# One list of 64-slot expert tiles with rows picked by matmul, in the MoE part of a hybrid decoder step

## The chip, the core and the metric

The kernel runs on one core of a Trainium2 chip. TensorE (PE in the profile) multiplies into PSUM banks; VectorE (DVE), ScalarE (ACT) and GpSimd (POOL) do the rest; SyncE (SP) issues most DMAs. Engines run side by side and wait for each other by semaphores. The metric is the device time of one execution in microseconds, lower is better. All data is float32.

## What is computed

One layer of a decoder for 304 tokens: 16 learned meta tokens, 256 prompt tokens and 8 x 4 sample tokens, 1024 wide. A mixer (a convolution branch and a gated-delta branch) adds to `h`; then a mixture of experts does. The change touches the second alone:

```python
def moe(xn, w_router, b_router, w_up, b_up, w_down, b_down):
    logits = (xf @ w_router + b_router)
    top_v, top_i = lax.top_k(logits, TOP_K)          # 4 of 32 experts for each token
    gates = jax.nn.softmax(top_v, axis=-1)
    ...
    def expert_block(args):                          # rows of one expert
        hmid = xblk @ w_up[e] + b_up[e]              # 1024 -> 2048
        hg = jnp.minimum(hmid[:, :D_FF], SWIGLU_LIMIT)
        hl = jnp.clip(hmid[:, D_FF:], -SWIGLU_LIMIT, SWIGLU_LIMIT)
        act = hg * jax.nn.sigmoid(SWIGLU_ALPHA * hg) * (hl + 1.0)
        return act @ w_down[e] + b_down[e]           # 1024 -> 1024
    ...
    # each token: the sum of its 4 experts' rows, weighted by its gates
h = h + moe(rmsnorm(h, norm_ffn), ...)
y_prompt = rmsnorm(hp, norm_final)[:, N_META:]       # meta rows are dropped
```

Up weights are 8 MB and down weights 4 MB for each expert.

## The kernel before

The mixer takes the first 640 us or so and is the same in both kernels. After it the router works: VectorE finds each token's four experts and its gates, PE counts with triangular matmuls which place the token has among those of its expert (L913 to L916), and VectorE turns this into a slot number (L1514 to L1540).

Experts are worked in blocks of 64 slots. Each of the 32 experts has one block, numbered like the expert. An expert with more than 64 tokens gets extra blocks behind those (up to 18, in a loop of `If`s), and its weights are loaded again for them. GpSimd scatters the token numbers into a table in HBM by 12 indirect DMAs (L564), reads the table back (L570), and for each block gathers the tokens' rows from a copy of `xn2` in HBM by an indirect DMA (`gather`, L575 to L586). The rows lie as two halves of 512 columns on partitions 0 to 63 and 64 to 127.

For each block PE (`expert`, L920) transposes the gathered rows `xg` (L923), puts the up bias into banks 1 and 2 by matmuls over two rows (L929), multiplies with the 8 chunks of the up weights (L935: four matmuls a chunk, alternately into the upper and lower 64 partitions; the profile shows each as two records), starts bank 4 with the down bias (L941), transposes the activations (L945), and multiplies with the 8 chunks of down weights (L951, two matmuls a chunk). ScalarE copies transposed tiles back (L1145, L1149), takes the sigmoid (L1147) and stores `y` to HBM (L1152). VectorE clamps and multiplies (L1562 to L1568) and empties the down bank (L1572). When all is done GpSimd gathers each token's four rows of `y` (L605), VectorE adds them weighted to `h`, and the last norm follows.

Weights are loaded by SyncE: `load_up` (L369) 1 MB, `load_down` (L372) 0.5 MB. There is one SBUF buffer for each chunk `k` of up (`wup[k]`) and down (`wdn[k]`). `load_block` (L390) issues for a block, in this order: up 0 to 7, each after PE's semaphore `up_used` says that the buffer's chunk was used by the block before; the two bias loads; down 0 to 7, each after `down_used`. SyncE runs its stream in order, so a wait holds everything behind it.

Of the kernel before, what the change touches and what calls it, by code (L numbers as in the profile page):

```python
# [20 lines left out]
P = 128  # L21
D = 1024
# [17 lines left out]
SLOTS = 64  # L40
XB = 18
NBLK = NE + XB
# [54 lines left out]
def build(nc, a):  # L97
    ctx = ExitStack()
    with ctx:
# [7 lines left out]
        xn2_d = nc.dram_tensor("xn2_d", (T, D), F32, kind="Internal").ap()  # L107
        tok_d = nc.dram_tensor("tok_d", (SLOTS, NBLK), I32, kind="Internal").ap()
        y_d = nc.dram_tensor("y_d", (NBLK * SLOTS, D), F32, kind="Internal").ap()

# [31 lines left out]
        half_col = small(1)  # L142
# [12 lines left out]
        iota_e = small(32)  # L155
        tokid = small(3, I32)
        tokt = small(NBLK, I32)
        info_i = small(1 + XB, I32)
        idxcol = small(1, I32)
# [5 lines left out]
        dli = small(12, I32).rearrange("p (c n) -> p c n", c=3)  # L165
        yli = small(12, I32).rearrange("p (c n) -> p c n", c=3)
        zero_i = small(NBLK, I32)
# [25 lines left out]
        def heads(u, R):  # L193
# [26 lines left out]
        ohm = temps[:, 512:896].rearrange("p (c r n) -> p c r n", c=3, r=TOPK)  # L220
        rt = [temps[:, 1024 + 96 * i:1120 + 96 * i].rearrange("p (c n) -> p c n", c=3) for i in range(9)]
        cnt, nbx, xs, ci = (temps[:, 2048 + 32 * i:2080 + 32 * i] for i in range(4))
        cs = [temps[:, 2304 + 32 * i:2336 + 32 * i] for i in range(2)]
        ixf = temps[:, 2400:2424].rearrange("p (c n) -> p c n", c=3)
        self_ = temps[:, 2432:2444].rearrange("p (c n) -> p c n", c=3)
        xio = temps[0:1, 2448:2448 + XB]
        info = temps[0:1, 2480:2480 + 1 + XB]
        bx = [temps[0:1, 2560 + 576 * i:3136 + 576 * i].rearrange("p (x e) -> p x e", x=XB) for i in range(3)]

        xg = qflat[:, 0:512]  # L230
        xgT = qflat[:, 512:1024].rearrange("p (c a n) -> p c a n", c=4, a=2)
        hg = qflat[:, 1024:1536]
        sg = qflat[:, 1536:2048]
        hl = qflat[:, 2048:2560]
        hgl = qflat[:, 2560:3072]
        act_h = qflat[:, 3072:3584]
        actT = qflat[:, 3584:4096].rearrange("p (c a n) -> p c a n", c=4, a=2)
        ysb = qflat[:, 4096:4608]
        brow = qflat[0:2, 4608:6144].rearrange("p (a n) -> p a n", a=3)
        halves = qflat[0:2, 6144:6272]  # L240
# [16 lines left out]
            y_mm_done y_mm_evac wout_in o_mm_done h_ready hrstd_ready xn2_ready xn2_stored xn2t_done  # L257
            xn2t_evac lg_done gsub_ready gexp_ready mask_ready pos_done idx_ready dl_ready yl_ready
            zero_in scattered tok_in tok_ready norms_in bias_in bias_used up_used down_used xg_in
            xgt_done xgt_ready hg_ready sg_ready act_ready actt_done actt_ready y_ready y_stored  # L260
            fsq_ready frstd_ready final_ready out_done sampleconf_out idx_copied conv_chain
            expert_chain""".split()
# [11 lines left out]
        b_up_v = a["b_up"][0].rearrange("e (a f n) -> f e a n", a=2, f=2)  # L274
        b_dn_v = a["b_down"][0].rearrange("e (f n) -> f e n", f=2)
# [13 lines left out]
        def _(sp):  # L289
# [84 lines left out]
            def load_bias(e):  # L374
                sp.dma_start(brow[:, 0:2, :], b_up_v[:, e, :, :]).then_inc(s["bias_in"], 16)
                sp.dma_start(brow[:, 2, :], b_dn_v[:, e, :]).then_inc(s["bias_in"], 16)


# [3 lines left out]
            load_bias(0)  # L382
# [37 lines left out]
        def _(pool):  # L420
# [15 lines left out]
            for v, c in ((c_eps, EPS), (c_one, 1.0), (c_epsq, P * EPS), (zero_i, 0)):  # L436
                nc.gpsimd.memset(v, c)
            nc.gpsimd.iota(tokid, pattern=[[128, 3]], base=0, channel_multiplier=1)
            then(nc.gpsimd.iota(iota_e, pattern=[[1, NE]], base=0, channel_multiplier=0,
                                allow_small_or_imprecise_dtypes=True))  # L440
            nc.gpsimd.tensor_scalar(half_col, tokid[:, 0:1], 64.0, None, ALU.is_ge)
# [4 lines left out]
            for lev in range(LEVELS):  # L446
# [17 lines left out]
            pool.dma_start(tok_d, zero_i[0:SLOTS, :]).then_inc(s["zero_in"], 16)  # L464

# [3 lines left out]
            pool.dma_start(y_d[NE * SLOTS:NBLK * SLOTS, :].rearrange("(p a) n -> p a n", p=P),  # L469
                           zs[:, 0:4, :].rearrange("p k n -> p (k n)")[:, 0:D].unsqueeze(1).to_broadcast((P, XB // 2, D))  # L470
# [86 lines left out]
            pool.wait_ge(s["xn2_ready"], 3)  # L557
            for c in range(3):
                pool.dma_start(xn2_d[128 * c:128 * c + ROWS[c], :], xn2[0:ROWS[c], c, :]).then_inc(s["xn2_stored"], 16)
            pool.wait_ge(s["zero_in"], 16)  # L560
            pool.wait_ge(s["dl_ready"], 1)
            for c in range(3):
                for r in range(TOPK):
                    pool.indirect_dma_start(  # L564
                        out=tok_d.rearrange("a (b c) -> (a b) c", c=1),
                        out_offset=bass.IndirectOffsetOnAxis(ap=dli[0:ROWS[c], c, r:r + 1].bitcast(U32), axis=0),
                        in_=tokid[0:ROWS[c], c:c + 1], in_offset=None).then_inc(s["scattered"], 16)
            pool.wait_ge(s["scattered"], 16 * 3 * TOPK)
            for f in range(2):
                pool.dma_start(tokt[64 * f:64 * f + 64, :], tok_d).then_inc(s["tok_in"], 16)  # L570
            pool.wait_ge(s["tok_ready"], 1)
            pool.wait_ge(s["xn2_stored"], 48)
            xn2_halves = xn2_d.rearrange("t (f n) -> (t f) n", f=2)

            def gather(b):  # L575

                if not first(b):
                    pool.wait_ge(s["xgt_done"], b)
                nc.gpsimd.tensor_copy(idxcol, tokt[:, bass.ds(b, 1)]).then_inc(s["idx_copied"], 1)  # L579
                pool.wait_ge(s["idx_copied"], b + 1)  # L580

                nc.gpsimd.tensor_tensor(wait_scratch, c_one, c_one, ALU.mult)
# [6 lines left out]
            with pool.Fori(1, NE) as b:  # L589
                gather(b)  # L590
            pool.wait_ge(s["idx_ready"], 1)
            nx = pool.value_load(info_i[0:1, 0:1], min_val=0, max_val=XB)
            with pool.Fori(0, XB) as x:
                with pool.If(x < nx):
                    gather(x + NE)
# [1029 lines left out]
```

## Time and profile before

| | us |
|---|---|
| median of 3 runs | 1876.53 (1875.14 to 1877.32) |
| span of the profiled execution | 1867.0 |
| what lies around the span, to the median | 9.5 |
| first PE work of block 0 | at 741.7 |
| end of the last down matmul | at 1824.65 |
| PE busy | 1574.5 (84%) |

The span is from the first to the last instruction of one profiled execution. Times in the rows further down are microseconds from its start. "Busy" merges instructions that overlap. The granted clock of PE is in shares of 2.4 GHz: 1.00 is that, 0.50 is 1.2 GHz.

### The profile page before, as it was taken

The numbers are of one execution on the slowest core, as the hardware profiler recorded it, in microseconds if no ns is written. First come the engines' busy times: TensorE is split into PE (matmuls) and PEld (weight loads), VectorE is DVE, ScalarE is ACT, GpSimd is POOL, SyncE is SP. The second block draws the span as 40 slices with busy tenths as digits, with TensorE's granted clock in tenths as the row PEclk, the third lists the DMA queues.
The fourth block names the chain that finished last, engine by engine and source line by source line (L and its number), as shares of the span: only waits on it lengthen the run. The fifth ranks groups of instructions, "written<-read, shape, count | busy, mean of one in ns | idle before, by whom it ended". The sixth has DMA issues, their size and how long they took to land.

```text
span 1867.0 us, 20282 instructions
## 1 busy us (share of the span) xinstructions
PE 1574.5 (84%) x6674; PEld 784.2 (42%) x6674; DVE 506.6 (27%) x1045; ACT 218.9 (12%) x452; POOL 238.3 (13%) x315
## 2 busy tenths in 40 slices
PE   5999999887897982989898988888988889898780
PEld 4677777576794541323222222222322222222220
DVE  2899361744415223010101010101010100111014
ACT  2111413211102020000000000000000000000002
POOL 2018102032205303000000000000000000000002
PEclk9999999998957985898989898999989998998885
DMA  8986564160002560999999999999999999999954
GB/s 146 227 159 108 109 132 107 20 190 0 1 1 90 165 245 12 361 418 418 418 417 418 406 420 414 420 417 405 416 420 415 400 416 405 417 419 418 376 240 138
DMA packets 181104, 519.19 MB, mean 278 GB/s; under 512 B 15602, under 2 KB 97570, under 8 KB 146188
## 3 DMA queue, kind: packets, MB, share of 16 engines
q1 hardware_dynamic: 168159, 484.37, 70.5%
q0 software_dynamic: 7472, 25.48, 3.9%
q10 hardware_dynamic: 5440, 8.92, 1.3%
q8 instruction: 19, 0.31, 0.1%
q14 instruction: 14, 0.11, 0.0%
HBM read 497.33 MB, written 22.23 MB: 278 GB/s over the span
## 4 chain that ended last, share of the span: by engine, by line
PE 47%; DMA 11%; issue 5%; DVE 5%; ACT 2%; ACTq 1%; POOL 1%; SPq 0%; POOLq 0%; DVEq 0%
PE bank L935 25%; DMA qkv<-in_b_down 10%; PE bank L951 8%; PE bank L886 2%; PE bank L929 2%; PE bank L874 2%; PE bank L814 1%; ACTq L1152 1%; PE bank L945 1%; PE bank L858 1%; PE bank L941 1%; DVE qkv L1568 1%; DVE qkv L1565 1%; DVE qkv L1563 1%; DVE qkv L1572 1%
## 5 line engine op out<-in xcount | busy, mean ns | idle before, releaser
L935 PE MATMUL bank<-arena,qkv 128*64 128x512 f32 x2176 | 503.1, 623 | 13.2 <-ACT qkv L1145 13.2
L935 PEld LDWEIGHTS bank<-arena,qkv 128*64 128x64 f32 x2176 | 159.2, 143 | 359.9 <-issue 327.2
L951 PE MATMUL bank<-arena,qkv 128*64 128x512 f32 x1088 | 287.0, 688 | 23.3 <-ACT qkv L1149 23.3
L653 PE MATMUL bank<-arena 128*128 128x304 f32 x1024 | 264.8, 421 | 3.7 <-DMA arena<-in_w_in 2.7
L653 PEld LDWEIGHTS bank<-arena 128*128 128x128 f32 x1024 | 195.2, 191 | 72.0 <-issue 5.5
L1562 DVE TENSOR_SCALAR qkv<-bank 128x512 f32<-128x512 f32 x34 | 23.5, 692 | 622.3 <-PE bank L935 622.3
L951 PEld LDWEIGHTS bank<-arena,qkv 128*64 128x64 f32 x1088 | 85.4, 157 | 205.6 <-issue 171.7
L579 POOL COPY misc<-misc 128x1 int32 (+1 forms) x34 | 6.2, 183 | 960.7 <-PE bank L923 958.9
L1239 DVE SCALAR_TENSOR_TENSOR acc<-arena,pcol,acc x240 | 126.3, 608 | 0.1
L1572 DVE COPY qkv<-bank 128x512 f32<-128x512 f32 x34 | 23.5, 692 | 346.2 <-PE bank L951 346.2
L929 PE MATMUL bank<-qkv 2*128 2x512 f32 x136 | 76.3, 684 | 32.8 <-DMA qkv<-in_b_down 32.8
L1147 ACT ACTIVATE qkv<-qkv 128x512 f32<-128x512 f32 x34 | 21.5, 631 | 559.3 <-DVE qkv L1562 559.3
L945 PE MATMUL bank<-ident,qkv 128*128 128x128 f32 x136 | 29.2, 352 | 64.0 <-DVE qkv L1568 64.0
L1145 ACT ACTIVATE qkv<-bank 128x512 f32<-128x512 f32 x34 | 20.3, 597 | 406.1 <-issue 367.9
L945 PEld LDWEIGHTS bank<-ident,qkv 128*128 128x128 f32 x136 | 18.7, 174 | 92.1 <-DVE qkv L1568 92.1
L923 PE MATMUL bank<-ident,qkv 128*128 128x128 f32 x136 | 22.7, 291 | 32.0 <-DMA qkv<-xn_d,misc 32.0
L929 PEld LDWEIGHTS bank<-qkv 2*128 2x128 f32 x136 | 24.1, 196 | 58.3 <-DMA qkv<-in_b_down 37.0
L785 PE MATMUL bank<-arena,temps 128*128 128x128 f32 (+1 forms) x240 | 34.4, 299 | 14.2 <-POOL temps L534 8.0
L874 PE MATMUL bank<-qkv,arena 128*128 128x304 f32 x128 | 36.8, 443 | 10.1 <-DVE qkv L1443 10.1
L886 PE MATMUL bank<-arena,gate 128*128 128x512 f32 (+1 forms) x96 | 43.3, 612 | 1.7 <-issue 1.7
L1239 DVE SCALAR_TENSOR_TENSOR qkv<-arena,pcol,qkv 128x272 f32 (+3 forms) x144 | 42.4, 372 | 0.0
L923 PEld LDWEIGHTS bank<-ident,qkv 128*128 128x128 f32 x136 | 14.5, 143 | 58.8 <-issue 58.8
(308 smaller groups left out, 1337.9 us busy)
## 6 DMA issues: line engine op xcount, KB each, us to landing
arena<-in_w_up SPq DMA_DIRECT2D x272, 1024.0 KB, 10.4
arena<-in_w_down SPq DMA_DIRECT2D x272, 512.0 KB, 11.9
arena<-in_w_in SPq DMA_DIRECT2D x64, 512.0 KB, 10.3
y_d<-qkv ACTq DMA_DIRECT2D x68, 128.0 KB, 6.1
y_d<-zs POOLq DMA_DIRECT2D x1, 4608.0 KB, 21.3
arena<-in_w_conf_out SPq DMA_DIRECT2D x8, 512.0 KB, 5.0
arena<-in_state_dn_S SPq DMA_DIRECT2D x8, 512.0 KB, 7.2
arena<-in_w_dn_out SPq DMA_DIRECT2D x1, 4096.0 KB, 17.1
```

The costliest lines, as they stand in the source:

```text
L653: last = mm(bank[2 * (j % 2) + f][:, 0:T], wring[:, j, k, P * f:P * (f + 1)], rhs[:, k, :], start=(k == 0), stop=(k == KC - 1))
L785: last = mm(bank[g][0:R, R * (h % 4):R * (h % 4 + 1)], um[0:R, h, :], xt[0:R, h, :], start=True, stop=True)
L874: last = mm(bank[m % 2][:, 0:T], proj[:, k, P * m:P * (m + 1)], qkv[:, k, :], start=(k == 0), stop=(k == KC - 1))
L886: last = mm(bk[0:ROWS[c], :], gate[:, k, tile_tokens(c)], wout[:, k, HALF * f:HALF * (f + 1)], start=(k == 0), stop=(k == KC - 1))
L923: last = nc.tensor.transpose(bank[0][:, P * q:P * (q + 1)], xg[:, P * q:P * (q + 1)], ident[:])
L929: mm(bank[1 + v][:], halves, brow[:, v, :], start=True, stop=False, skip_group_check=True)
L935: last = mm(bank[1 + v][64 * f:64 * f + 64, :], xgT[:, k % 4, k // 4, :], wup[k][:, D * v + HALF * f:D * v + HALF * (f + 1)], start=False, ...
L945: last = nc.tensor.transpose(bank[3][:, P * q:P * (q + 1)], act_h[:, P * q:P * (q + 1)], ident[:])
L951: last = mm(bank[4][64 * f:64 * f + 64, :], actT[:, k % 4, k // 4, :], wdn[k][:, HALF * f:HALF * (f + 1)], start=False, stop=(k == KC - 1) ...
L1239: last = stt(out, src(tap), weight(tap), out, ALU.mult, ALU.add)
L1562: v.tensor_scalar(hg, bank[1][:], 7.0, None, ALU.min).then_inc(s["hg_ready"], 1)
L1572: v.tensor_copy(ysb, bank[4][:]).then_inc(s["y_ready"], 1)
```

## The change

- Slots: one list of 64-slot tiles sorted by expert. An expert with more tokens has consecutive tiles. Meta tokens take no slot (their output is dropped). The list's length (32 to 49) and the expert of each tile are made on VectorE (`etab`, `info_i`) and read into registers.
- Loads: each expert's weights once. A load waits for the last tile of the expert before (`used`).
- Rows: no table and no gathers through HBM. For each tile VectorE compares every token's four slots with the tile's 64 (`match`), GpSimd adds the four to a one-hot matrix `pmat` (`choose`), and PE multiplies it with `xn2` in SBUF (`gather`, 6 matmuls).
- Biases: all experts' up biases stay in SBUF, and a one-hot `sel` picks one by matmul; the down biases, weighted by the gates, are added to `h` once, after tile 15 (`add_down_bias`).
- Order on PE: the down matmuls of a tile are worked in the step of the next tile, between and behind the two halves of its up matmuls. ScalarE and VectorE follow suit.
- The loop over extra blocks moves into the middle of the list (`HEAD` = 16).

The core of the diff (`G` is 2 and `W` 512, so the form of the matmuls stays; what is left out is set-up of names, the same step for the first and last tile, and unrolled ends):

```diff
 @@ SyncE
-            def load_block(b, e):
+            sp.wait_ge(s["idx_ready"], 1)
+            with sp.Fori(1, NE) as e:
+                used = sp.value_load(info_i[0:1, bass.ds(e + NT, 1)], min_val=1, max_val=KC * NT)
                 for k in range(KC):
-                    sp.wait_ge(s["up_used"], KC * b + k - (KC - 1))
+                    sp.wait_ge(s["up_used"], used + k)
                     load_up(e, k)
-                sp.wait_ge(s["bias_used"], b)
-                load_bias(e)
                 for k in range(KC):
-                    sp.wait_ge(s["down_used"], KC * b + k - (KC - 1))
+                    sp.wait_ge(s["down_used"], used + k)
                     load_down(e, k)
-
-            with sp.Fori(1, NE) as b:
-                load_block(b, b)
-            sp.wait_ge(s["idx_ready"], 1)
-            nx = sp.value_load(info_i[0:1, 0:1], min_val=0, max_val=XB)
-            with sp.Fori(0, XB) as x:
-                with sp.If(x < nx):
-                    e = sp.value_load(info_i[0:1, bass.ds(x + 1, 1)], min_val=0, max_val=NE - 1)
-                    load_block(x + NE, e)
...
 @@ GpSimd
-            for c in range(3):
-                for r in range(TOPK):
-                    pool.indirect_dma_start(
-                        out=tok_d.rearrange("a (b c) -> (a b) c", c=1),
...
+            def choose(b):
+                if not first(b):
+                    pool.wait_ge(s["p_ready"], b)
+                pool.wait_ge(s["match_ready"], b + 1)
+                gt_(psum2, peq[:, :, 0:2, :], peq[:, :, 2:4, :], ALU.add).then_inc(s["match_used"], 1)
+                pool.wait_ge(s["match_used"], b + 1)
+                if not first(b):
+                    pool.wait_ge(s["gathered"], b)
+                gt_(pmat, psum2[:, :, 0, :], psum2[:, :, 1, :], ALU.add).then_inc(s["p_ready"], 1)
+                if first(b):
+                    pool.wait_ge(s["idx_ready"], 1)
+                else:
+                    pool.wait_ge(s["bias_used"], b)
+                gt_(sel[0:NE * G], qsel[0:NE * G], selcol[0:NE * G, bass.ds(b, 1)].to_broadcast((NE * G, P)), ALU.mult
+                    ).then_inc(s["sel_ready"], 1)
...
 @@ TensorE
+            def gather(b):
+                pe.wait_ge(s["p_ready"], b + 1)
+                for c in range(3):
+                    for q in range(G):
+                        last = mm(bank[0][SL * q:SL * (q + 1), 0:W], pmat[0:ROWS[c], c, :],
+                                  xn2[0:ROWS[c], c, W * q:W * (q + 1)], start=(c == 0), stop=(c == 2),
+                                  skip_group_check=True)
+                last.then_inc(s["gathered"], 1)
...
+            def tile_step(b):
+                prev = b - 1
+                now_in, prev_in = landed_for(b), landed_for(prev)
+                up_bias(b)
+                up(b, range(0, 4), now_in)
+                gather(b + 1)
+                turn(act_h, bank[4], s["act_ready"], b, s["actt_done"])
+                down(prev, range(0, 4), prev_in)
+                up(b, range(4, KC), now_in)
+                turn(xg, bank[1], s["xg_copied"], b + 2, s["xgt_done"])
+                down(prev, range(4, KC), prev_in)
...
+            tile_step(1)
+            with pe.Fori(2, HEAD) as b:
+                tile_step(b)
+            add_down_bias()
             nx = pe.value_load(info_i[0:1, 0:1], min_val=0, max_val=XB)
             with pe.Fori(0, XB) as x:
                 with pe.If(x < nx):
-                    expert(x + NE)
+                    tile_step(x + HEAD)
+            with pe.Fori(0, NE - HEAD) as i:
+                tile_step(i + nx + HEAD)
+            turn(act_h, bank[4], s["act_ready"], nx + NE, s["actt_done"])
+            down(nx + (NE - 1), range(KC), 16 * NE)
...
 @@ ScalarE
+            def tile_step(b):
+                copy_xg(b + 1)
+                copy_actt(b - 1)
+                copy_xgt(b + 1)
+                sigmoid(b)
+                store_y(b - 1)
...
 @@ VectorE
+            def match(b):
+                if not first(b):
+                    dve.wait_ge(s["match_ready"], b)
+                v.tensor_tensor(destb, destm, tbase[:, bass.ds(b, 1)].unsqueeze(2).to_broadcast((P, 3, TOPK)),
+                                ALU.subtract).then_inc(s["shifted"], 1)
+                dve.wait_ge(s["shifted"], b + 1)
+                if not first(b):
+                    dve.wait_ge(s["match_used"], b)
+                v.tensor_tensor(peq, iota_t[:, 0:SL].unsqueeze(1).unsqueeze(1).to_broadcast((P, 3, TOPK, SL)),
+                                destb.unsqueeze(3).to_broadcast((P, 3, TOPK, SL)), ALU.is_equal
+                                ).then_inc(s["match_ready"], 1)
...
+            def tile_step(b):
+                activate(b)
+                match(b + 2)
+                take_y(b - 1)
```

On PE, the end of up and the start of down in a block of the kernel before, where up 3 is followed by up 4 without anything between (L935 is up, L941 the down bias, L945 the transposes, L951 down; a row gives line, output and operands, size, count, and in brackets the semaphores waited for):

```order
L935 MATMUL bank<-arena,qkv 64x512 [waits up_in7]
L935 MATMUL bank<-arena,qkv 64x512 x3
L941 MATMUL bank<-qkv 128x512
L945 MATMUL bank<-ident,qkv 128x128 [waits act_ready]
L945 MATMUL bank<-ident,qkv 128x128 x3
L951 MATMUL bank<-arena,qkv 64x512 [waits down_in0,actt_ready]
L951 MATMUL bank<-arena,qkv 64x512
```

In the change, in the middle of a step (L950 is up of this tile, L918 the row picking for the next, L927 the transposes, L962 down of the tile before):

```order
L950 MATMUL bank<-arena,gate 64x512 [waits up_in3]
L950 MATMUL bank<-arena,gate 64x512 x3
L915 REGISTER_ALU
L918 MATMUL bank<-qkv 64x512 [waits p_ready]
L918 MATMUL bank<-qkv 64x512 x5
L927 MATMUL bank<-ident,gate 128x128 [waits act_ready]
L927 MATMUL bank<-ident,gate 128x128 x3
L957 REGISTER_ALU [waits actt_ready]
L962 MATMUL bank<-arena,gate 64x512 [waits down_in0,y_ready]
L962 MATMUL bank<-arena,gate 64x512
L962 MATMUL bank<-arena,gate 64x512 [waits down_in1]
```

Between up 3 and up 4 now stand the row picking, the transposes and down 0 to 3; down 4 to 7 stand behind up 7.

On SyncE, at the start of the loop that loads experts 1 to 31, before (L369 is an up load):

```order
L400 UNCONDITIONAL_BRANCH
L400 ISA
L369 ISA [waits up_used]
L369 DMA arena<-in_w_up 128x2048
L392 REGISTER_ALU
L369 ISA [waits up_used]
```

and in the change (L376 is an up load, and the eight of them are followed by eight L379, down, as before):

```order
L396 UNCONDITIONAL_BRANCH [waits idx_ready]
L396 ISA
L397 TENSOR_LOAD misc
L397 ISA x2
L376 ISA [waits up_used]
L376 DMA arena<-in_w_up 128x2048
L399 REGISTER_ALU
```

A register load has come in at the head, and the order of up and down loads has stayed.

## Rows read from the trace of the kernel before

**Rows 1.** The page's first parts: spans, and 40 slices of the span.
```profile
span 1867.0 us, 20282 instructions
PE   5999999887897982989898988888988889898780
DMA  8986564160002560999999999999999999999954
```

**Rows 2.** Windows of single blocks: stretch, length, engines' busy us, PEclk, DMA share, GB/s.
```profile
900.00:928.44 28.44, 25.25 (x112) 8.50 (x111) 3.37 (x5) 1.83 (x3) 1.37 (x3) 1.00 1.02 419
928.44:964.45 36.01, 30.28 (x113) 9.58 (x111) 3.37 (x5) 1.82 (x3) 1.37 (x3) 0.86 1.02 415
```

**Rows 3.** The page's groups: one VectorE clamp for each block.
```profile
L1562 DVE TENSOR_SCALAR qkv<-bank 128x512 f32<-128x512 f32 x34 | 23.5, 692 | 622.3 <-PE bank L935 622.3
```

**Rows 4.** Timeline of PE in one block: start, duration, operation, idle before.
```profile
900.59 1.98 PE L929 MATMUL bank<-qkv 2*128 2x512 f32 x4
903.19 13.95 PE L935 MATMUL bank<-arena,qkv 128*64 128x512 f32 x64 [0.62 <-ACT qkv L1145]
...
920.08 0.65 PE L945 MATMUL bank<-ident,qkv 128*128 128x128 f32 x4 [1.89 <-DVE qkv L1568]
921.42 7.09 PE L951 MATMUL bank<-arena,qkv 128*64 128x512 f32 x32 [0.69 <-ACT qkv L1149]
```

**Rows 5.** SyncE: issues of one block, and its waits from 820 to 1700 us.
```profile
905.32 12.34 SPq L369 DMA_DIRECT2D arena<-in_w_up  x8
...
SPq L369 <- PE bank L935: 387.8, 220, 10.4
SPq L372 <- PE bank L951: 208.1, 224, 4.8
```

**Rows 6.** Four up loads issued to an idle queue, and the DMA before them.
```profile
680.00:683.00 3.00, 3.00 (x13) 1.25 (x12) 0.65 (x2) 0.00 (x0) 0.00 (x0) 1.00 0.00 0
...
L369 SPq DMA_DIRECT2D arena<-in_w_up x4: 327/438/653, 682.3 to 683.7; - x4
...
DMA to landing us min/median/max: 4.8/8.0/12.5
```

**Rows 7.** The chain that ended last, from the slot count to block 0.
```profile
710.25 0.11 DVE temps L1515
...
715.72 0.57 DVE temps L1538
...
717.91 1.08 POOL tok_d L564
...
741.72 1.08 PE bank L923 x4
742.80 3.71 PE bank L929 x4
746.51 16.52 PE bank L935 x64
```

**Rows 8.** Timeline of PE after longer waits, in two blocks.
```profile
932.25 3.42 PE L929 MATMUL bank<-qkv 2*128 2x512 f32 x4 [3.15 <-DMA qkv<-in_b_down]
935.60 15.86 PE L935 MATMUL bank<-arena,qkv 128*64 128x512 f32 x64
...
1027.42 3.02 PE L929 MATMUL bank<-qkv 2*128 2x512 f32 x4 [2.85 <-DMA qkv<-in_b_down]
1030.38 16.25 PE L935 MATMUL bank<-arena,qkv 128*64 128x512 f32 x64
```

**Rows 9.** Groups by form: the nearest GpSimd operation to the new ones.
```profile
L489 POOL TENSOR_TENSOR temps<-arena,pcol 128x256 f32 x30 | 19.6, 653 | 6.2 <-POOL acc L492 6.0 <-POOL acc L486 0.2
```

**Rows 10.** The chain: first and last piece of GpSimd's 16 untaken loop turns.
```profile
1762.64 0.04 POOLq L594
...
1769.96 0.04 POOLq L593
```

**Rows 11.** Timeline of PE: the last down matmuls.
```profile
1815.87 8.78 PE L951 MATMUL bank<-arena,qkv 128*64 128x512 f32 x32 [0.69 <-ACT qkv L1149]
```

More of the change, by code:

```diff
@@ L39 @@
 TOPK = 4
-SLOTS = 64
-XB = 18
-NBLK = NE + XB
+SL = 64
+G = P // SL
+W = D // G
+XB = ((T - META) * TOPK - NE) // SL
+NT = NE + XB
+XPAD = -(-XB * SL // P)
+HEAD = NE // 2
 HALF = 512
@@ new lines, in build @@
+        bup = moe_q(2 * W)
+        bdn = moe_q(D)[0:NE, :]
+        qsel, sel = moe_q(P), moe_q(P)
+        pmat = moe_q(3 * SL).rearrange("p (c n) -> p c n", c=3)
+        peq = moe_q(3 * TOPK * SL).rearrange("p (c r n) -> p c r n", c=3, r=TOPK)
+        psum2 = moe_q(6 * SL).rearrange("p (c r n) -> p c r n", c=3, r=2)
+        destm, destb = (moe_q(12).rearrange("p (c n) -> p c n", c=3) for _ in range(2))
+        tbase, selcol = moe_q(NT + 2), moe_q(NT + 1)
+        gt = moe_q(T)[0:NE, :]
+        gateflat = gate[:, :, :].rearrange("p k n -> p (k n)")
@@ L588, in _ @@
[L588 to L591 removed]
+            gt_ = nc.gpsimd.tensor_tensor
+            def choose(b):
+                if not first(b):
+                    pool.wait_ge(s["p_ready"], b)
[11 more added lines that the diff above has]
+                    ).then_inc(s["sel_ready"], 1)
@@ L592, in _ @@
+            choose(0)
+            with pool.Fori(1, HEAD + 1) as b:
+                choose(b)
             nx = pool.value_load(info_i[0:1, 0:1], min_val=0, max_val=XB)
@@ L937, in expert, with up @@
+            def up(b, ks, landed):
+                pe.wait_ge(s["xgt_ready"], b + 1)
+                for k in ks:
+                    q0, i = divmod(k, W // P)
+                    pe.wait_ge(up_in[k], landed)
+                    for v in range(2 if G == 2 else 1):
+                        for q in range(G):
+                            last = mm(hidden(q)[v], xgT[:, i, SL * q0:SL * (q0 + 1)], parts(wup[k], q)[v],
                                       start=False, stop=(k == KC - 1), skip_group_check=True)
@@ L938, in expert, with down @@
                     last.then_inc(s["up_used"], 1)
+            def down(b, ks, landed):
+                pe.wait_ge(s["actt_ready"], b + 1)
                 if not first(b):
                     pe.wait_ge(s["y_ready"], b)
-                mm(bank[4][:], halves, brow[:, 2, :], start=True, stop=False, skip_group_check=True
-                   ).then_inc(s["bias_used"], 1)
-                pe.wait_ge(s["act_ready"], b + 1)
-                for q in range(4):
-                    last = nc.tensor.transpose(bank[3][:, P * q:P * (q + 1)], act_h[:, P * q:P * (q + 1)], ident[:])
@@ L956, in _ @@
-            pe.wait_ge(s["tok_ready"], 1)
-            expert(0)
-            with pe.Fori(1, NE) as b:
-                expert(b)
+                for k in ks:
+                    q0, i = divmod(k, W // P)
+                    pe.wait_ge(down_in[k], landed)
+                    for q in range(G):
+                        last = mm(bank[6][SL * q:SL * (q + 1), 0:W], actT[:, i, SL * q0:SL * (q0 + 1)],
+                                  wdn[k][:, W * q:W * (q + 1)], start=(k == 0), stop=(k == KC - 1),
+                                  skip_group_check=True)
+                    last.then_inc(s["down_used"], 1)
@@ new lines, in add_down_bias @@
+            def add_down_bias():
+                pe.wait_ge(s["gm_ready"], 1)
+                for c in range(3):
+                    last = nc.tensor.transpose(bank[5][0:NE, P * c:P * c + ROWS[c]], gmat[0:ROWS[c], c, :],
+                                               ident[0:ROWS[c], 0:ROWS[c]])
+                last.then_inc(s["bdown_done"], 1)
+                pe.wait_ge(s["gm_ready"], 2)
+                for c in range(3):
+                    for f in range(2):
+                        i = 2 * c + f
+                        if i >= 2:
+                            pe.wait_ge(s["bdown_added"], i - 1)
+                        mm(bank[(5, 7)[f]][0:ROWS[c], :], gt[:, tile_tokens(c)], bdn[:, HALF * f:HALF * (f + 1)],
+                           start=True, stop=True).then_inc(s["bdown_done"], 1)
@@ L1161, in _ @@
                 with act.If(x < nx):
-                    expert(x + NE)
+                    tile_step(x + HEAD)
+            with act.Fori(0, NE - HEAD) as i:
+                tile_step(i + nx + HEAD)
+            copy_actt(nx + (NE - 1))
+            store_y(nx + (NE - 1))
             for c in range(3):
@@ L1579, in _ @@
                 with dve.If(xx < nx):
-                    expert(xx + NE)
+                    tile_step(xx + HEAD)
+            with dve.Fori(0, NE - HEAD) as i:
+                tile_step(i + nx + HEAD)
+            take_y(nx + (NE - 1))
             for c in range(3):
```

304 lines of the change are left out of this document (153 added, 151 removed).

## The prediction

> **What bounds the kernel now.** I read the whole-span view first, then the expert loop piece by piece. The page's slices [rows 1] show two halves: up to slice 16 the mixer, which the change doesn't touch, and from there the expert loop, with the DMA engines at nine tenths or more throughout and TensorE (PE) at eight or nine. The per-block windows [rows 2] say the same of single blocks: 415 to 419 GB/s whether the block took 28.4 or 36.0 us. One expert's weights are 8 transfers of 1 MB (up) and 8 of 0.5 MB (down), 12.58 MB; at 418 GB/s that is 2.51 us for an up transfer, 1.25 us for a down one and 30.1 us for an expert. Block 0 starts at 741.7 us [rows 7] and the last down matmul ends at 1815.87 + 8.78 = 1824.65 us [rows 11], so 34 blocks (the count in [rows 3]) take 1083 us, 31.8 each. PE's own work for a block that never waits for a DMA is the window from 900.00 to 928.44 [rows 2], 28.4 us, with its pieces in [rows 4]. So PE and DMA are within two microseconds of each other, and the DMA is what keeps PE from running ahead.
>
> The question for the change is therefore when each load can be issued. SyncE (SP) issues all weight loads from one instruction stream, and its waits [rows 5] are all for PE: each load waits until the buffer chunk it overwrites was used. There is one buffer per chunk, so nothing is loaded a whole expert ahead. In the kernel before this is harmless: PE does up 0 to 7, then down 0 to 7, SP waits in the same order, and the issues [rows 5] follow PE chunk by chunk, 12.34 us for eight ups inside PE's 13.95 us.
>
> **What the change makes of that order.** PE now works in the order up(b, 0-3), gather(b+1), down(b-1, 0-3), up(b, 4-7), down(b-1, 4-7): the down of a tile comes in the step of the next tile. SP's order is as before: up(e) 0 to 7, down(e) 0 to 7, up(e+1) 0 to 7. A load of down(e, 7) waits until down(e-1, 7) was used, and that is now the very last thing of step e. Up(e+1, 0) stands behind it in SP's stream. Its buffer has been free since early in step e, yet it is issued only when step e is over, and step e+1 needs it as its first real work. This is the new wait, at every expert but a few. I call the end of a step E and follow one step.
>
> - DMA: down 4 to 7 are freed 0.89 us apart (7.09 / 8 [rows 4]), the first at E-2.66. Four transfers of 1.25 us end at E+2.36. Up 0 follows with 2.51 us, and a landing takes about 2.3 us beyond the transfer: the fastest of four 1 MB loads issued to an idle queue landed in 4.8 us [rows 6], 4.8 - 2.51 = 2.3. So up 0 lands at E+7.2, up 3 at E+14.7, up 7 at E+24.7.
> - PE: bias, 2 matmuls, 1.98 us [rows 4], then it waits some 5.2 us. Up 0-3 are four pieces of 13.95 / 8 = 1.74 us, slower to land than to use, so they end at E+14.7+1.74 = E+16.4.
> - Gather: 6 matmuls of 512 columns into alternating 64-partition halves, the form of the 32 up matmuls: 6/32 x 13.95 = 2.6 us, at E+19.1. The old gather was a DMA and cost PE nothing, so this is new work on the path. It takes 6 instead of no matmuls; one of three bias matmuls is gone.
> - Four transposes and ScalarE's copy: from 920.08 to 921.42, 1.34 us [rows 4], E+20.4. Half of down 3.55 us, E+23.9. Half of up 6.98 us, E+30.9 (its last chunk landed at E+24.7). Transposes 0.6, half of down 3.55: E+35.1.
>
> VectorE's and ScalarE's chain (the 1.89 us before L945 in [rows 4]) is now covered by the next up matmuls, a real gain. So are the matching on VectorE (768 elements; 384 took 558 ns [rows 7]) and the sums on GpSimd (384 and 192 elements beside 256 in 653 ns [rows 9]); they have most of a step. PE's work without waits is 27.6 us by these rows, 0.8 less than the 28.4 of before. But the wait of 5.2 us, and 2.3 us that up 0-3 lose to their landings, come on top: a step takes 35.1 us where a block took 31.8.
>
> **The clock.** After waits of 3.15 and 2.85 us for the bias the granted clock was at its lower level (1.2 GHz): bias and up took 3.42 + 15.86 and 3.02 + 16.25 us instead of 1.98 + 13.95 [rows 8], 3.35 us of loss each. A 5.2 us wait will do it again. For about 7 us after E+7.2 an up chunk takes 3.5 instead of 1.74 us, two chunks, to E+14.2; the other two end at E+17.7 instead of E+16.4. That is +1.3 at most if the low level lasts as in these rows, nothing if half as long. Against this, waits of 1.89 + 0.69 us before the down matmuls, after which they took 8.78 instead of 7.09 us in the last block [rows 4, 11], go. I take +1.2, so 36.3 us for a step; the bounds are 35.1 and 38.5: after the start at 741.7 us the low level lasted 10 us of work (bias 3.71, and up 16.52 instead of 13.95, [rows 7]), and three chunks of up at it would make 37.9; the rest is for the shorter waits later in the step.
>
> By the Trainium skill, "TensorE: Matmul & The Clock Gate" (The HAM clock gate), the ramp penalty is under 1% of a typical span, which would be under 19 us; my 1.2 x 29 is 35 us. The rows at lower clock decide, since the wait here recurs in each step.
>
> By the Trainium skill, "DMA: Bandwidth & Descriptors" (Anatomy of one DMA), semaphore waits happen on the issuing sequencer before dispatch, and a DMA takes 2.0 us plus bytes / 436e3: an estimate of 4.4 us for 1 MB where [rows 6] show 4.8. With that, up 3 would land 0.9 us sooner, 26 us over the loop; the row is used.
>
> **How many steps.** The router's choices follow from the inputs: with all 304 tokens two experts have over 64 slots (67 each), 34 blocks as [rows 3] show. Without the 16 meta tokens one has 65, the next 64: 33 tiles. While expert 8's second tile runs, its weights stay, nothing can be loaded, and SP stands at up(9), which now goes out during that tile. So tiles 9 and 10 have their weights in time. Tile 1 has too, since up(1) is issued during tile 0. 33 - 4 leaves 29 steps with the wait. Two tiles of reloads are saved, 25.2 MB, but on a path that is no longer limited by bytes.
>
> **The sum, against the profiled execution.** The one before has a span of 1867.0 us; the median is 1876.5, so 9.5 lie outside.
> - Start. From 717.9 to 741.7 us [rows 7] the old path scatters token numbers, reads them back and gathers by DMA; all of it goes. In its place, from the count at 710.2: VectorE's shorter slot arithmetic, one 384-element multiply and reduce, a 768-element compare (1.1 us by [rows 7]), about 6 us; GpSimd 1.1 us; six gather matmuls at the lower clock 5.2; two copies and the transposes 2.5; bias 3.8. Up of tile 0 starts at about 728 instead of 746.5 [rows 7], 18.5 us earlier (bounds 13 and 23). The table of experts is made on VectorE meanwhile (3.4 us for 1632 elements twice).
> - Tile 0: 16.57 [rows 7] + 2.6 + 0.6 = 19.8, at 748. Step 1: 27.6 and PE's two register loads, which no row shows (0 to 4 us, 1 taken; in the waiting steps they hide in the wait, and SP's one hides behind the 2.36 us of queued downs): 776.
> - 29 x 36.3 = 1053: 1829. Tiles 9 and 10: 57: 1886.
> - In the middle, once: the down bias, 6 matmuls of 0.99 us and their copies, 7.4 us; and 16 untaken turns of the loop over second tiles, as long on PE as the 7.3 us they take on GpSimd [rows 10]. Each falls into a wait of 5.2: +4, 1890.5.
> - Last tile: its down 4-7 land at E+4.7; 1.34 + 7.09: 1899. Then the gather of y and the end as before, 1867.0 - 1824.65 = 42.4 [rows 1, 11]: span 1941. With 9.5: 1951 us, 4% slower.
>
> **The rivals.**
> *The loads run ahead all the same.* If SP did not hold up(e+1) back, a step would take what the DMA takes, 30.2 us: 1951 - 29 x 6.1 = 1774, 5% faster. For it speaks that PE has only 27.6 us of work in a step for 30.1 us of bytes; against it the order on both engines. 7%. Break-even lies at 36.3 - 74.5/29 = 33.7 us for a step, so the 5.2 us wait would have to shrink by half.
> *The clock stays low for much of a step.* The 10 us after 741.7 are not the end of what can be. Landing-limited ups leave PE idle 30% of the time. If the lower level lasts some 14 us, to E+21, up 0-3 end at E+21.1 and the gather at E+23.7 or later: about 40 us a step, 2058 us. 8%.
> *The new DMA-free gather is a loss of its own, and nothing waits.* Steps of PE's 28.6 us under a DMA of 30.2: hidden. It is the first rival's time.
> *It does not do what it says.* Were weights loaded for each tile, there would be one reload more and the same wait: within 10 us of the forecast.
>
> **How the numbers follow.** The forecast, steps of 35.1 to 38.5 us, has 0.83: 1951, with its bounds 29 x -1.2 = -35 and 29 x 2.2 = +64, and the start's 5. The low clock has 0.08 (and 0.01 for worse), the loads that run ahead 0.07, a time near the old one 0.01. What this kernel's measurement can tell from no change is about 0.2%. Range 1905 to 2015. Faster 0.07, same 0.01, slower 0.92.
>
> **What would show it.** In the profile after: up loads in the DMA issues number 256 instead of 272; PE's idle before the first up matmuls (L950) is released by DMA in_w_up, some 5 us in 29 steps, 150 us or more; SP's waits for the down matmuls (L962) are long, with the eight up issues right behind each; DMA share in the loop falls from 1.02 to about 0.85 (30.1 / 36.3) and 350 GB/s; the first up starts near 728 us. Wrong would be: no idle at up, 418 GB/s in the loop, or first ups landing while the previous step still runs.

## The result: 6.7% slower, by the mechanism predicted and 47 us more of it

The changed kernel takes 1998.3 us (median, 1995.0 to 2000.5), the one before 1875.8. The ratio is 1.067, with a 95% interval of 1.064 to 1.070. The prediction was 1951 us with a range of 1905 to 2015. The profiled run took 2000.5 us, of which the span is 1998.7.

The page after, against [rows 1]:

```profile
span 1998.7 us, 21111 instructions
PE   5899999788879868786889778878868868877871
DMA  7966554420022727889986899888898889889884
L950 PE MATMUL bank<-arena,gate 128*64 128x512 f32 x2112 | 528.4, 655 | 213.4 <-DMA arena<-in_w_up 213.3
L1654 DVE TENSOR_SCALAR gate<-bank 128x512 f32<-128x512 f32 x33 | 22.8, 692 | 1041.4 <-PE bank L950 1041.4
arena<-in_w_up SPq DMA_DIRECT2D x256, 1024.0 KB, 13.3
```

The DMA digits fell from nines to mostly eights in the expert loop. There are 33 tiles (one L1654 each) and 256 up loads, as counted. The up matmuls wait 213 us for their weights.

One step in the middle, on PE (start, duration, operation, idle before). L939 is the bias, L950 up, L918 the row picking, L927 transposes, L962 down; it answers to [rows 4]:

```profile
1218.05 1.98 PE L939 MATMUL bank<-qkv 64*128 64x512 f32 x4
1227.54 6.71 PE L950 MATMUL bank<-arena,gate 128*64 128x512 f32 x24 [7.51 <-DMA arena<-in_w_up]
1234.74 1.94 PE L950 MATMUL bank<-arena,gate 128*64 128x512 f32 x8 [0.50 <-DMA arena<-in_w_up]
1236.51 2.89 PE L918 MATMUL bank<-qkv 128*64 128x512 f32 x12
1239.34 0.66 PE L927 MATMUL bank<-ident,gate 128*128 128x128 f32 x4
1240.87 3.65 PE L962 MATMUL bank<-arena,gate 128*64 128x512 f32 x16 [0.88 <-ACT gate L1210]
```

and SyncE over the same time, which answers to [rows 5] (L379 is a down load, L376 an up load), with its waits over the whole span:

```profile
1204.79 13.84 SPq L379 DMA_DIRECT2D arena<-in_w_down  x8
1219.83 5.11 SPq L376 DMA_DIRECT2D arena<-in_w_up  x8
1242.24 2.79 SPq L379 DMA_DIRECT2D arena<-in_w_down  x4
...
SPq L379 <- PE bank L962: 864.2, 246, 20.9
```

The last down matmul of the step before ended with L939's start, 1218.1 us. The eight down loads are spread over 13.84 us before it, and the eight up loads come right behind, in 5.11 us, without a wait: the up buffers had all been free since up 7 of that step, which ended at 1213.9. PE starts up 0 at 1227.5. SyncE spends 864 us waiting to issue down loads, with the up loads behind them.

### The profile page after: what moved, and what is told of

Its sections match the earlier page's. It is cut to its first block, busy times and chain, and to the rows that moved or that the text cites. A ratio compares the mean times of both kernels' runs of the same rounds, so it can differ in the third digit from the quotient of the medians.

```text
span 1998.7 us, 21111 instructions
## 1 busy us (share of the span) xinstructions
PE 1597.2 (80%) x6925; PEld 812.7 (41%) x6926; DVE 542.2 (27%) x1110; ACT 233.4 (12%) x484; POOL 245.3 (12%) x298
## 4 chain that ended last, share of the span: by engine, by line
PE 48%; DMA 14%; issue 5%; SPq 2%; DVE 2%; ACT 2%; POOL 1%; POOLq 0%; ACTq 0%; DVEq 0%
PE bank L950 21%; DMA arena<-in_w_up 14%; PE bank L962 11%; PE bank L918 5%; PE bank L869 2%; PE bank L857 2%; PE bank L927 1%; PE bank L797 1%; SPq L376 1%; ACT gate L1210 1%; PE bank L939 1%; PE bank L841 1%; SPq L397 1%; SPq L379 1%; DVE xrow L1700 1%
## 5 line engine op out<-in xcount | busy, mean ns | idle before, releaser
L950 PE MATMUL bank<-arena,gate 128*64 128x512 f32 x2112 | 528.4, 655 | 213.4 <-DMA arena<-in_w_up 213.3
L950 PEld LDWEIGHTS bank<-arena,gate 128*64 128x64 f32 x2112 | 180.4, 151 | 554.7 <-issue 507.7
L1654 DVE TENSOR_SCALAR gate<-bank 128x512 f32<-128x512 f32 x33 | 22.8, 692 | 1041.4 <-PE bank L950 1041.4
L962 PE MATMUL bank<-arena,gate 128*64 128x512 f32 x1056 | 242.6, 601 | 30.5 <-ACT gate L1210 30.5
L559 POOL TENSOR_TENSOR qkv<-qkv 128x384 f32<-128x384 f32 x34 | 35.2, 1036 | 1141.7 <-DVE qkv L1628 1141.7
L962 PEld LDWEIGHTS bank<-arena,gate 128*64 128x64 f32 x1056 | 77.3, 137 | 151.9 <-issue 150.9
L1202 ACT ACTIVATE gate<-bank 128x512 f32<-128x512 f32 x34 | 20.3, 598 | 779.1 <-PE bank L918 779.1
L918 PE MATMUL bank<-qkv 128*64 128x512 f32 (+1 forms) x408 | 100.5, 610 | 9.9 <-POOL qkv L563 9.9
L939 PE MATMUL bank<-qkv 64*128 64x512 f32 x132 | 69.4, 647 | 11.6 <-issue 10.7
L1206 ACT ACTIVATE gate<-bank 128x512 f32<-128x512 f32 x34 | 20.3, 598 | 372.0 <-PE bank L927 372.0
L918 PEld LDWEIGHTS bank<-qkv 128*64 128x64 f32 (+1 forms) x408 | 26.9, 137 | 76.9 <-issue 76.9
L927 PEld LDWEIGHTS bank<-ident,gate 128*128 128x128 f32 x268 | 28.1, 141 | 55.3 <-issue 53.5
L939 PEld LDWEIGHTS bank<-qkv 64*128 64x128 f32 x132 | 23.0, 194 | 55.2 <-issue 55.2
L927 PE MATMUL bank<-ident,gate 128*128 128x128 f32 x268 | 44.0, 287 | 0.7 <-ACT gate L1202 0.7
L857 PE MATMUL bank<-qkv,arena 128*128 128x304 f32 x128 | 36.3, 438 | 10.3 <-DVE qkv L1525 10.3
L529 POOL TENSOR_TENSOR temps<-arena,lmask 128x1024 f32<-128x1024 f32 (+1 forms) x15 | 31.6, 2105 | 53.5 <-PE bank L768 44.0
```

Of the source, the lines that this page charges most:

```text
L529: nc.gpsimd.tensor_tensor(um[0:R], uu[0:R], lmask[0:R, bass.ds(lev, 1), 0:R].to_broadcast((R, H, R)), ALU.mult).then_inc(s["um_ready"], 1)
L559: gt_(psum2, peq[:, :, 0:2, :], peq[:, :, 2:4, :], ALU.add).then_inc(s["match_used"], 1)
L857: last = mm(bank[m % 2][:, 0:T], proj[:, k, P * m:P * (m + 1)], qkv[:, k, :], start=(k == 0), stop=(k == KC - 1))
L918: last = mm(bank[0][SL * q:SL * (q + 1), 0:W], pmat[0:ROWS[c], c, :], xn2[0:ROWS[c], c, W * q:W * (q + 1)], start=(c == 0), stop=(c == 2), ...
L927: last = nc.tensor.transpose(dst[:, P * i:P * (i + 1)], src[:, P * i:P * (i + 1)], ident[:])
L939: last = mm(bank[2 + v][:], sel[0:NE * G], flat[:, W * v:W * (v + 1)], start=True, stop=False, skip_group_check=True)
```

## Experiments

A step is from one L939 to the next. In the changed kernel 27 steps have the wait. Without the steps of tile 15 (which holds the down bias) and of the last tile, 25 are left, and they take 37.9 us on average (948.0 us in all; the 14 from 1374.26 to 1905.76 take 531.5, 38.0 each). The steps of tiles 9 and 10, which have no wait, take 27.8.

### Loads in TensorE's order (e1), and TensorE in the loads' order (e5)

If the order of SyncE's stream is the cause, either side can be turned. e1 changes SyncE alone. `used_of` reads the register value that `used` had before, and `used < prev + (KC + 1)` is true when expert e-1 has one tile:

```diff
...
+            ups(1, used_of(1), range(KC))
+            with sp.Fori(2, NE) as e:
+                prev, used = used_of(e - 1), used_of(e)
+                with sp.If(used < prev + (KC + 1)):
+                    ups(e, used, range(0, 4))
+                    downs(e - 1, prev, range(0, 4))
+                    ups(e, used, range(4, KC))
+                    downs(e - 1, prev, range(4, KC))
+                with sp.If(used > prev + (KC + 1)):
+                    downs(e - 1, prev, range(KC))
+                    ups(e, used, range(KC))
+            downs(NE - 1, used_of(NE - 1), range(KC))
```

> Only SyncE's order is changed: for an expert whose predecessor has one tile, up 0-3 of the expert, down 0-3 of the predecessor, up 4-7, down 4-7, which is the order in which TensorE frees the buffers. TensorE's work is untouched. Theory A (the loads stand behind each other in SyncE's stream): the wait of 7.3 to 8.2 us before the up matmuls goes nearly away, a step falls from 37.8 us to what the DMA takes, 30.1 to 31 us, and the time from 1998 to about 1998 - 29 x 7 = 1790 to 1810 us. Rival B (the rate of the DMA is the limit, 340 GB/s in this kernel's loop whatever the order, from the stores of y and gaps between issues): 12.58 MB at 340 GB/s is 37 us, steps stay at 37 us and the time at 1975 to 1998 us. Rival C (TensorE's granted clock stays low): same as B within 20 us.

e5 leaves SyncE and changes TensorE, and ScalarE and VectorE with it:

```diff
             def tile_step(b):
-                prev = b - 1
-                now_in, prev_in = landed_for(b), landed_for(prev)
+                now_in = landed_for(b)
                 up_bias(b)
-                up(b, range(0, 4), now_in)
+                up(b, range(KC), now_in)
                 gather(b + 1)
-                turn(act_h, bank[4], s["act_ready"], b, s["actt_done"])
-                down(prev, range(0, 4), prev_in)
-                up(b, range(4, KC), now_in)
+                turn(act_h, bank[4], s["act_ready"], b + 1, s["actt_done"])
                 turn(xg, bank[1], s["xg_copied"], b + 2, s["xgt_done"])
-                down(prev, range(4, KC), prev_in)
+                down(b, range(KC), now_in)
...
```

> SyncE is as in the changed kernel. TensorE works up 0 to 7, the row picking for the next tile, both transposes, then down 0 to 7 of the same tile; ScalarE and VectorE follow. The row picking stands where the chain over VectorE and ScalarE would leave TensorE idle. Theory A: the buffers are freed in SyncE's order again, so the wait at the step's start goes; TensorE has 28 us of work, the DMA 30.1: steps of 30.1 to 31.5 us, 1790 to 1830 us in all. Rival B (rate of the DMA): 1975 us or more. Rival D (the merit of the changed order is that it covers the chain over VectorE and ScalarE, and without it TensorE waits 3 us more): steps of 33 us, 1860 us.

Measured: e1 1755.5 us (ratio to the kernel before 0.938, 0.934 to 0.941), e5 1749.1 us (0.934, 0.930 to 0.937). Both beat both kernels, and both went further than expected. PE's waits from 740 to 1700 us, of e1 and then of e5 (line, released by, total, times, longest; in e1's numbering L979 is down, L956 the bias, L967 up):

```profile
PE bank L979 <- ACT gate L1227: 27.8, 32, 0.9
PE bank L956 <- issue: 20.8, 12, 10.3
PE bank L967 <- DMA arena<-in_w_up: 10.0, 12, 1.3
```

```profile
PE bank L950 <- DMA arena<-in_w_up: 35.8, 62, 0.8
PE bank L939 <- issue: 8.8, 1, 8.8
PE bank L927 <- DVE gate L1646: 6.7, 32, 0.2
PE bank L962 <- ACT gate L1200: 6.3, 32, 0.2
```

The wait for up weights fell from 213 us to 10 and 36, none of them over 1.3 us. One window of e5 and then one of the changed kernel (stretch, length, busy us of PE, PEld, DVE, ACT, POOL, PEclk, DMA share, GB/s):

```profile
1500.00:1600.00 100.00, 89.53 (x386) 27.24 (x388) 13.20 (x21) 6.96 (x12) 5.94 (x9) 1.00 1.02 418
```

```profile
1104.73:1255.50 150.77, 114.53 (x483) 39.87 (x481) 17.61 (x28) 9.16 (x16) 7.91 (x13) 0.91 0.88 341
```

That settles rivals B and C: the same loads through the same SyncE stream go at 418 GB/s, and in that window the granted clock is at its upper level with nothing done for it. Rival D falls too. e5 has no split of the down matmuls, and yet the chain over VectorE and ScalarE costs it 0.2 + 0.2 us a tile, since the row picking fills that time. So the split earned nothing here that the row picking alone didn't.

### The order turned round (e10)

e5 with the down loads of an expert ahead of its up loads:

```diff
                 for k in range(KC):
-                    sp.wait_ge(s["up_used"], used + k)
-                    load_up(e, k)
-                for k in range(KC):
                     sp.wait_ge(s["down_used"], used + k)
                     load_down(e, k)
+                for k in range(KC):
+                    sp.wait_ge(s["up_used"], used + k)
+                    load_up(e, k)
```

> e5, the fast one, with one thing changed: SyncE issues an expert's down loads ahead of its up loads, while TensorE still works up before down. Theory A by its own arithmetic: the first down load waits for the first down matmul of the step before, the last for its end E; eight down transfers take 10 us from about E-5.4, so up 0 lands at about E+9.5, up 7 at E+27, then 1.7 us of matmuls, 4.3 to the first down matmul and 7.1: steps of 39 to 40.5 us where e5 has 30.2, 1990 to 2060 us in all. If the order of loads in SyncE's stream mattered little, and it was the split of the down matmuls that cost the time, the time stays near 1750.

Measured: 2133 us, against e5's 1749. Two steps of it:

```profile
1206.00 1.98 PE L939 MATMUL bank<-qkv 64*128 64x512 f32 x4
1217.52 9.51 PE L950 MATMUL bank<-arena,gate 128*64 128x512 f32 x32 [9.54 <-DMA arena<-in_w_up]
...
1248.03 1.98 PE L939 MATMUL bank<-qkv 64*128 64x512 f32 x4
1259.72 7.18 PE L950 MATMUL bank<-arena,gate 128*64 128x512 f32 x24 [9.71 <-DMA arena<-in_w_up]
```

The wait is where the theory puts it, and the order of two loops costs 384 us. The size is not the theory's: 2133 lies above the 1990 to 2060 expected. Steps are 42.0 us, not 39 to 40.5, and up 0 starts 11.5 us after the step's end, not 9.5. That is 2 us late, as in the changed kernel; that it is for the same reason was not tried. The other part is e5, whose steps average 28.9 us over the same tiles, not 30.2.

### Is the row picking on the path? (e6, e9)

Both pick the rows from tokens 0 to 127 alone; those from the other tokens are left out:

```diff
-                for c in range(3):
+                for c in range(1):
...
```

> The changed kernel with the row picking for tokens 0 to 127 alone (2 of 6 matmuls a tile), so the rows of the other tokens are left out. TensorE has 1.9 us less in each step. Theory A puts the row picking on the path that sets a step (TensorE never idle between the landing of up 3 and the step's end, except 0.9 us for a copy): steps fall by 1.5 to 1.9 us, the time by 45 to 60 us, to about 1945. If the rate of the DMA sets the step, nothing changes (within 8 us).

> The same cut as e6 (rows of tokens 0 to 127 alone are picked; those of the others are left out), but on e5. Theory: e5's steps are set by the DMA (418 GB/s), so 1.9 us less of TensorE's work in each step changes the time by less than 10 us, where on the changed kernel it took 70. If e5 is still bound by TensorE, it falls by 45 us or more.

Measured: on the changed kernel 1928 us (one run), 70 less; on e5 1752, no less (1749 whole). In the changed kernel the matmuls went from 2.89 to 1.03 us a tile:

```profile
1202.02 1.03 PE L918 MATMUL bank<-qkv 128*64 128x512 f32 x4
```

That is 1.86 x 33 = 61 us. From the first step's start to the last's the time fell by 59 (1171.8 to 1113.2); the other 10 us or so lie ahead of it, since tile 0 starts at 724.0 instead of 733.9, and only some 3 of them can be the picking for tile 0. On e5 the matmuls shrank just as far, and the wait for VectorE behind them grew in their place:

```profile
1213.65 1.14 PE L927 MATMUL bank<-ident,gate 128*128 128x128 f32 x8 [0.21 <-DVE gate L1646]
```

```profile
1214.52 1.09 PE L927 MATMUL bank<-ident,gate 128*128 128x128 f32 x8 [2.08 <-DVE gate L1646]
```

(first e5, then e9). Over the loop that wait is 68.4 us in e9, 61.7 more than in e5, about the whole of the 61 saved. So e9 came out as expected, but not for the reason I gave: the chain on VectorE took the 1.9 us before the DMA could, and e9 can't tell what the DMA would have covered. What both show is that the new operation is paid for where TensorE's work sets the step, and that two thirds of it were free in e5.

### What the clock costs (e11)

```diff
                 up_bias(b)
+                for _ in range(6):
+                    mm(bank[0][:], ident[:], xn2[:, 0, 0:HALF], start=True, stop=True)
                 up(b, range(0, 4), now_in)
```

> The changed kernel with 6 more matmuls (128x512, some 6 us at the full clock, into a bank that is free then) in the wait of 7.3 to 8.2 us for up 0. They add no wait if they end before up 0 lands. They keep TensorE busy, so that its granted clock should not fall to 1.2 GHz: this measures what the clock costs in a step. In the changed kernel up 0-3 took 9.3 to 10.1 us in 14 of 28 steps, and 6.7 to 7.1 us, a wait of 0.2 to 0.6 for up 3, and 1.9 us in the others. If the clock costs what I charged for it (1.2 us in 29 steps), the time falls by 35 us; if the landings cover it, by 0 to 15 us.

Measured: 2017 us, 19 more than the changed kernel. The six matmuls take 5.42 us, and the five steps that have no wait (tiles 1, 9, 10, 16, 17) pay them: the step of tile 1 went from 27.6 to 32.9 us, those of tiles 9 and 10 from 27.8 to 33.2, that of 16 from 41.7 to 46.9, that of 17 from 30.9 to 36.9. That is 27 us. In the others they did what they were for:

```profile
1224.99 1.98 PE L939 MATMUL bank<-qkv 64*128 64x512 f32 x4
1226.90 5.42 PE L978 MATMUL bank<-qkv,ident 128*128 128x512 f32 x12
1234.62 1.94 PE L950 MATMUL bank<-arena,gate 128*64 128x512 f32 x8 [2.30 <-DMA arena<-in_w_up]
1237.03 1.94 PE L950 MATMUL bank<-arena,gate 128*64 128x512 f32 x8 [0.47 <-DMA arena<-in_w_up]
1239.50 1.94 PE L950 MATMUL bank<-arena,gate 128*64 128x512 f32 x8 [0.54 <-DMA arena<-in_w_up]
...
1262.74 1.98 PE L939 MATMUL bank<-qkv 64*128 64x512 f32 x4
```

Up 0 starts at the full clock (the mean from 800 to 1000 us is 0.98, after 0.87 in the changed kernel), and yet each chunk then waits for its landing, 2.5 us apart. The 25 waiting steps average 37.80 us, against 37.92. So the filled waits won 3 us, 0.12 us a waiting step: that is what the low clock costs there, where I had charged 1.2 us a step and 35 in all. The medians would say 8 us (27 paid, 19 seen), but the profiled run of e11 starts tile 0 at 727.3 us and that of the changed kernel at 733.9; from there to the start of the last step e11 takes 22.9 us more (1194.7 for 1171.8). I did not foresee the five steps, which cost more than the experiment could win.

### Where the missing 2 us are (e3, e4, e8)

e3 moves SyncE's register loads ahead of the down loads, e4 moves ScalarE's store of y away from the step's end, e8 does both:

```diff
-            with sp.Fori(1, NE) as e:
-                used = sp.value_load(info_i[0:1, bass.ds(e + NT, 1)], min_val=1, max_val=KC * NT)
...
+            with sp.Fori(2, NE) as e:
+                prev, used = used_of(e - 1), used_of(e)
+                for k in range(KC):
+                    sp.wait_ge(s["down_used"], prev + k)
+                    load_down(e - 1, k)
                 for k in range(KC):
                     sp.wait_ge(s["up_used"], used + k)
                     load_up(e, k)
...
```

```diff
                 copy_actt(b - 1)
+                if store:
+                    store_y(b - 2)
                 copy_xgt(b + 1)
                 sigmoid(b)
-                store_y(b - 1)
```

> Same order of all loads on SyncE as in the changed kernel, but the register loads of the loop's head are moved ahead of the eight down loads, so that up 0 of the next expert is issued right behind down 7. In the changed kernel it is issued 1.7 us after the last down matmul, and lands 9.3 to 10 us after it. If this is a term of the sum that I had at nothing, the wait shrinks by 1.2 us in 29 steps and the time falls by some 35 us, to 1965. If the queued down transfers cover it, as the prediction had it, the time stays within 8 us of 1998.

> The changed kernel, but ScalarE stores a tile's y half a step later, behind the copy that precedes the first down matmuls, instead of right at the step's end, where the first up transfer is awaited. The trace of the changed kernel shows 310 to 350 GB/s in the 5 us after the step's end, with the DMA busy, and 418 and more later; up 0 lands 9.3 us after the end, 2.1 later than predicted. If the store's two transfers (0.26 MB in small packets) are what slows them, up 0 lands 1 to 1.5 us earlier and the time falls by 25 to 45 us from 1998. If they are only in the way with their bytes, by 0.6 us a step, 18 us. If something else holds up 0 back, within 6 us of 1998.

> The store moved as in e4 and the register loads early as in e3 (which alone gave 1990 in one run). With the store out of the way the queue of down transfers is shorter at the moment when up 0 is issued 1.7 us after the step's end, so the register loads may come to the path. If they do, this is 10 to 25 us under e4; if the queued downs still cover them, within 6 us of e4.

Measured: e3 1989.7 us (one run), e4 1983.1, e8 1981.8. e8 lies within 1.3 us of e4, and their waiting steps are alike (37.43 and 37.47 us), so the register loads are covered, as the prediction had it. In e3's one run the waiting steps are 37.70 us, 0.2 less than in the changed kernel; why, I leave open. The store costs 0.45 us in each waiting step (37.92 to 37.47), 11 us in all; the rest of the 15 between the medians is mostly ahead of tile 0, which starts at 728.6 instead of 733.9. The wait for up weights went from 213 to 190 us, and part of that was given back in slower up matmuls at the low clock (9.59 us for up 0-3 in the step that starts at E = 1211.1, with no wait for up 3).

What is left shows in windows of e4 around that step's start, with no store near. The first of its last four down loads is issued at 1208.81:

```profile
1207.00:1208.81 1.81, 1.81 (x11) 0.86 (x12) 1.62 (x3) 1.11 (x2) 0.00 (x0) 1.00 0.00 0
1208.81:1209.60 0.79, 0.79 (x6) 0.29 (x4) 0.76 (x2) 0.00 (x0) 0.00 (x0) 1.00 0.00 0
1209.60:1211.20 1.60, 1.60 (x9) 0.35 (x5) 1.33 (x3) 0.00 (x0) 0.15 (x1) 1.00 0.88 261
1211.20:1212.90 1.70, 1.70 (x5) 0.60 (x4) 0.69 (x1) 0.00 (x0) 1.43 (x2) 1.00 0.86 275
1212.90:1214.10 1.20, 0.21 (x1) 0.00 (x0) 0.00 (x0) 0.00 (x0) 0.39 (x1) 1.00 0.97 242
1214.10:1216.10 2.00, 0.00 (x0) 0.00 (x0) 0.00 (x0) 0.00 (x0) 0.00 (x0) 0.74 1.02 404
```

For 0.79 us after the issue nothing moves, and then the rate is 242 to 275 GB/s, although the down loads are issued faster than 418 GB/s could take them and the DMA engines count as 86 to 97% busy. By 1214.1 some 1.2 MB have moved, where 418 GB/s from the issue on would have moved all 2.1 MB of the four; the 0.9 MB missing are 2.2 us at that rate. Only when several up loads are queued does the rate come up. In four other steps of e4 nothing moves until 1.6 us before the step's start either, and the rates up to 2.9 us behind it are 215 to 330 GB/s. Why the transfers are slow was not tried. Their size alone is not it, since e5's window at 418 GB/s holds down loads of 0.5 MB too.

## Why the prediction was right, and where it was off

- **What bounds the kernel now, and the order on SyncE.** Right. Waits released by in_w_up were foreseen as 150 us or more and are 213. In the steps the DMA share is 0.88 and the rate 341 GB/s, for 0.85 and 350. 27 steps have the wait (7.3 to 8.2 us before up 0); tiles 1, 9 and 10 have not, as foreseen. Tiles 16 and 17 haven't either, which I had not foreseen: the down bias, added once in the step of tile 15 (46.1 us), and the untaken turns of the loop, 10.3 us on PE, gave their loads time. e1, e5 and e10 show it from three sides.
- **Up 0 at E+7.2.** This is the term that was mis-sized: up 0 starts at 1227.54 with E = 1218.05, so E+9.5 (E+9.7 on average). I had let the four down transfers run at 418 GB/s from the moment of their issue, 1.25 us each. In e4, without the store, they start 0.8 us after it and run at 242 to 275 GB/s. And the store of y stands in the same microseconds, an issue that I had not costed in its new place: 0.45 us a step by e4. Up 3 started at E+16.7, not E+14.7.
- **The rest of the step.** Gather 2.89 for 2.6, copy and transposes 1.53 for 1.34, the other pieces to within 0.1 us. In the step shown, 35.1 and 2.0 for up 3 and 0.4 for these make 37.5, and it took 37.45.
- **The clock.** 1.2 us a step was wrong, and wrongly argued: I took the loss from rows in which PE had work waiting [rows 8]. Here the next chunk had mostly not landed, and the low clock filled the time to its landing. e11 makes it 0.12 us a step, 3 us in all. (The bound with three slow chunks is 38.1 us by its own terms, not 37.9.) The Trainium skill's figure for the ramp, under 1% of a typical span ("TensorE: Matmul & The Clock Gate", The HAM clock gate), was nearer than my estimate, on this kernel.
- **Sum.** 26 steps of 37.9 instead of 36.3 are 42 of the 47 us; the three steps in the middle (tiles 15 to 17) took 118.8 us for 112.9. Since 1.1 of the clock's 1.2 us should not have been there, the landings and the rest were short by 2.7 us a step, and part of the miss was hidden by luck: two wrong sizes of opposite sign.
- **Start.** From the end of the counting matmuls to up 0 of tile 0 I had 18.2 us (709.8 to 728), and it is 18.6 (717.7 to 736.3). The mixer in front of it, the same code, took 8 us longer in this profiled execution than in the one before. I had taken the 9.5 us between the profiled span before and its median as lying outside any span; in this run 1.8 us do. The two nearly cancel.
- **The rival that the loads run ahead** was priced at 1774 us for a step of 30.2. e1 is that kernel, with TensorE's order kept: 1755, at 411 GB/s from 740 to 1700 us (e5 1749, at 412). The price was too high because it let all 29 steps take the DMA's 30.2 us and added the steps of tiles 9 and 10 and the down bias on top. In e1 nine steps take 30.7 us, and 16 take 27.8, TensorE's own time. As I read it, it can run that far ahead since SyncE's loads catch up in the middle steps, which are long for TensorE.

The DMA formula of the Trainium skill ("DMA: Bandwidth & Descriptors", Anatomy of one DMA) was fitted there to DMAs that GpSimd issues; SyncE issues these loads. It would have put up 3 0.9 us sooner, and so further from what was measured. The same section says that a semaphore wait is served on the issuing sequencer before dispatch. e1, e5 and e10 agree with that, in 1755, 1749 and 2133 us.

## What to carry to other kernels

A stream of loads with waits should stand in the order in which the consumer frees the buffers. Whoever reorders the consumer has to look at what every queue waits for next and what stands behind it: here the whole change cost 122 us, and with either side put right it gains 118 (e1) or 125 (e5), so that the mismatch of the two orders alone is worth some 245. Before charging a slow clock, or crediting a hidden chain, ask whether the engine would have had data for the time saved.

## What I had not expected of the hardware

- After an idle stretch of the DMA, 0.5 MB loads move nothing for 0.8 us and then 242 to 275 GB/s, where a queue of up and down loads in e5 keeps 418; busy shares (0.86 to 0.97) don't tell.
- Two stores of 128 KB at the wrong moment in each step cost 11 us over 25 steps.
- Sixteen untaken turns of a register loop cost TensorE 8.8 to 10.3 us once (`L956 <- issue` and `L939 <- issue` above).
- A wait of 7.5 us brought the granted clock to 0.50 (1.2 GHz), and it cost about 0.1 us a step, since the landings set the pace behind it.
